# A kernel with a PEER expert mixer: one and a half heads of the quartered gather in each routing round instead of one

## What was changed

A routing round holds three sections of eight dots (half a head each) at three places of the round: ahead of the search for the first keys, behind the first search of pairs, and between the second search of keys and that of pairs. So heads 0 to 9 and the first half of head 10 lie in routing, and the table stage keeps the other half and heads 11 to 15, with 8, 18, 18, 18, 17 and 17 quads in place of 12 a head. PE combines each section one place later; the combine of a round's third section opens the next round. The result of block 0 is copied and stored in round 6 of routing, where `h` of block 1 is loaded too; both blocks use one PSUM tile. The loops over rounds are unrolled. In the dense stage the loads of `h` go from SP's queue to ACT's.

```diff
@@ -55,6 +55,8 @@
 CARRIED = 2 * HEADS
+PER_ROUND = 3
+IN_ROUTING = PER_ROUND * (NB - 1)
 NCHUNK = 4
...
@@ -843,10 +845,10 @@
-    def issue(self, pool, table, n, p):
+    def issue(self, pool, table, n, p, slots=range(TOPK)):
         free = self.slot_free if table is self.u else self.u_used
-        for j in range(TOPK):
+        for j in slots:
             pool.wait_ge(free, n * TOPK + (j + 1))
@@ -949,15 +951,21 @@
-    def stage(self, pool, n, p, b, in_block):
+    def stage(self, pool, n, p):
+        b, in_block = n // HEADS, n % HEADS
+        if in_block == 0:
+            pool.wait_ge(self.relaid, (b + 1) * 8 * 16)
         pool.tensor_copy(self.ring.wanted[:, p, :].rearrange("p (k g) -> p k g", g=4),
-                         self.picked[:, b, :, bass.ds(in_block * 4, 4)].rearrange("p g k -> p k g")
+                         self.picked[:, b, :, in_block * 4:in_block * 4 + 4].rearrange("p g k -> p k g")
                          ).then_inc(self.ring.staged, 1)
+        if (n, j) == (0, 0) or (n, j) == (HEADS, 0):
+            dve.wait_ge(self.h4_loaded, (n // HEADS + 1) * 4 * 16)
+            dve.wait_ge(self.relaid, (n // HEADS + 1) * 8 * 16)
         self.ring.dot(dve, n, j, self.h[:, j % 4, :], self.dots)
@@ -966,13 +974,15 @@
-    def weigh(self, dve, n, b, in_block, half):
+    def weigh(self, dve, n, half):
+        b, in_block = n // HEADS, n % HEADS
         of = slice(half * self.width, (half + 1) * self.width)
                           self.dots_gelu[:, of].rearrange("p (k g) -> p k g", g=4),
-                          self.weights[:, b, :, bass.ds(in_block * 4 + half * 2, 2)].rearrange("p g k -> p k g"),
+                          self.weights[:, b, :, in_block * 4 + half * 2:in_block * 4 + half * 2 + 2]
+                          .rearrange("p g k -> p k g"),
                           ALU.mult).then_inc(self.coef_ready, 1)
@@ -985,7 +995,7 @@
-    def combine(self, pe, n, k, y_ps, first=False, last=False):
+    def combine(self, pe, n, k, y_ps):
@@ -995,12 +1005,12 @@
                                 self.ring.slots[:, j, i * BANK:(i + 1) * BANK],
-                                start=(first and k == 0), stop=(last and k == 3))
+                                start=(n % HEADS == 0 and k == 0), stop=(n % HEADS == HEADS - 1 and k == 3))
         ins.then_inc(self.ring.slot_free, 4)
 def routing_block(nc, ga, y_ps, w_q, w_q_loaded, keysT, experts, gates, ident, eps, ss2, x1_dram, cond_dram,
-                  h_dram, hT_dram, experts_dram, gates_dram, g_norm2):
+                  h_dram, hT_dram, y_dram, experts_dram, gates_dram, g_norm2):
...
@@ -1072,13 +1083,24 @@
         spread_ready = sem("spread_ready")
+        y_copied = sem("y_copied_r")
+        y_stored = sem("y_stored_r")
         chainq = sem("chainq")
-        def half_slots(half):
-            return range(half * ga.width, (half + 1) * ga.width)
+        SWITCH = 2 * HEADS // PER_ROUND + 1
+        y_at = 2 * HEADS
+        def sections(b):
+            return range(PER_ROUND * (b - 1), PER_ROUND * b)
+        def slots_of(s):
+            return range((s % 2) * ga.width, (s % 2 + 1) * ga.width)
+        def fours_of(s):
+            return range((s % 2) * 2, (s % 2) * 2 + 2)
@@ -1114,29 +1136,30 @@
             ga.relay(sp, 1, experts_dram[1], gates_dram[1])
-            with sp.Fori(2, NB - 1) as b:
+            for b in range(2, NB):
                 store(b)
-                reload(b + 1)
-            store(NB - 1)
+                if b < NB - 1:
+                    reload(b + 1)
+                if b == SWITCH:
+                    sp.wait_ge(ga.ring.u_used, HEADS * TOPK)
+                    ga.load_h(sp, h_dram[1])
+            sp.wait_ge(y_copied, 1)
+            sp.dma_start(y_dram[0], y_sb).then_inc(y_stored, 16)
+            sp.wait_ge(y_stored, 16)
             sp.wait_ge(h_stored, 16 * NB)
             pool.iota(sixteen_i[:, :], pattern=[[1, TOPK]], base=0, channel_multiplier=0).then_inc(iota_done, 1)
-            pool.wait_ge(ga.relaid, 8 * 16)
-            def head(n, p):
-                ga.stage(pool, n, p, 0, n)
-                ga.ring.issue(pool, ga.ring.u, n, p)
-            with pool.Fori(0, HEADS // 2 - 1) as pair:
-                for p in range(2):
-                    head(pair * 2 + p, p)
-                    ga.ring.issue(pool, ga.ring.v, pair * 2 + p, p)
-            head(HEADS - 2, 0)
-            ga.ring.issue(pool, ga.ring.v, HEADS - 2, 0)
-            head(HEADS - 1, 1)
+            for n in range(IN_ROUTING // 2):
+                ga.stage(pool, n, n % 2)
+                ga.ring.issue(pool, ga.ring.u, n, n % 2)
+                ga.ring.issue(pool, ga.ring.v, n, n % 2)
+            n = IN_ROUTING // 2
+            ga.stage(pool, n, n % 2)
+            ga.ring.issue(pool, ga.ring.u, n, n % 2)
+            ga.ring.issue(pool, ga.ring.v, n, n % 2, slots_of(2 * n))
@@ -1170,24 +1193,35 @@
+            def gelu(s):
+                ga.gelu(act, s // 2, s % 2)
+            def diagonals(s):
+                for j in slots_of(s):
+                    ga.diagonal(act, s // 2, j)
             def round(b, more=True):
-                n = b - 1
+                s0, s1, s2 = sections(b)
+                if s0 > 0:
+                    diagonals(s0 - 1)
                 query(b, 1)
                     norm(b + 1)
-                ga.gelu(act, n, 0)
+                gelu(s0)
+                diagonals(s0)
                 spread_out(b, 0)
-                for j in half_slots(0):
-                    ga.diagonal(act, n, j)
+                gelu(s1)
                 if more:
                     turned(b + 1)
-                ga.gelu(act, n, 1)
+                diagonals(s1)
+                if s1 == y_at:
+                    act.wait_ge(ga.ring.slot_free, (HEADS + 1) * TOPK)
+                    act.copy(y_sb, y_ps[:, :, :].rearrange("p a n -> p (a n)")).then_inc(y_copied, 1)
                 if more:
                     query(b + 1, 0)
+                gelu(s2)
                 spread_out(b, 1)
                 softmax(b)
-                for j in half_slots(1):
-                    ga.diagonal(act, n, j)
...
@@ -1224,15 +1257,22 @@
-            def round(b, first=False, more=True):
+            def combine(s):
+                if s == y_at:
+                    pe.wait_ge(y_copied, 1)
+                for k in fours_of(s):
+                    ga.combine(pe, s // 2, k, y_ps)
+            def round(b, more=True):
+                s0, s1, s2 = sections(b)
+                if s0 > 0:
+                    combine(s0 - 1)
                 query(b, 1)
-                for k in (0, 1):
-                    ga.combine(pe, b - 1, k, y_ps, first)
+                combine(s0)
                 if more:
                     query(b + 1, 0)
-                for k in (2, 3):
-                    ga.combine(pe, b - 1, k, y_ps)
+                combine(s1)
...
@@ -1281,6 +1319,9 @@
                                 ).then_inc(scores_free, 1)
+            def choose_pairs(b, g):
                 pairs = top[:, :, :].rearrange("p (h i) k -> p i h k", i=2)
@@ -1335,13 +1376,21 @@
-            def gate(b):
+            def choose(b, g):
+                choose_keys(b, g)
+                choose_pairs(b, g)
+            def gate(b, section=None):
                 dve.tensor_tensor(best[:, :, :], best[:, :, :], over_heads, ALU.subtract).then_inc(less_max, 1)
+                if section is not None:
+                    ga.weigh(dve, section // 2, section % 2)
+                    if y_at in sections(b):
+                        dve.wait_ge(y_stored, 16)
                 decode(b, NG - 1)
@@ -1353,10 +1402,12 @@
-            def dots(n, half):
-                for j in half_slots(half):
-                    ga.dot(dve, n, j)
+            def dots(s):
+                for j in slots_of(s):
+                    ga.dot(dve, s // 2, j)
+            def weigh(s):
+                ga.weigh(dve, s // 2, s % 2)
@@ -1376,28 +1427,29 @@
             ga.fold_ident(dve, ident)
-            dve.wait_ge(ga.h4_loaded, 4 * 16)
-            dve.wait_ge(ga.relaid, 8 * 16)
             def round(b, more=True):
+                s0, s1, s2 = sections(b)
                 cq.round(False)
-                dots(b - 1, 0)
-                choose(b, 0)
-                ga.weigh(dve, b - 1, 0, b - 1, 0)
+                dots(s0)
+                choose_keys(b, 0)
+                weigh(s0)
+                choose_pairs(b, 0)
+                dots(s1)
                 if more:
                 decode(b, 0)
-                dots(b - 1, 1)
-                choose(b, 1)
-                ga.weigh(dve, b - 1, 0, b - 1, 1)
-                gate(b)
-            with dve.Fori(1, NB - 1) as b:
-                round(b)
-            round(NB - 1, more=False)
-def table_block(nc, ga, y_first_ps, experts, gates, ident, h_dram, y_dram, table_dram):
+                weigh(s1)
+                choose_keys(b, 1)
+                dots(s2)
+                choose_pairs(b, 1)
```

(99 more changed lines are left out.)

## The computation

```python
def peer_ffn(h, w_q, sub_keys, expert_u, expert_v):
    q = (hf @ w_q).reshape(T, PEER_HEADS, 2, D_HALF)
    s = jnp.einsum('thid,hind->thin', q, sub_keys)
    sv, si = lax.top_k(s, TOPK)
    cand = (sv[:, :, 0, :, None] + sv[:, :, 1, None, :]).reshape(T, PEER_HEADS, TOPK * TOPK)
    cidx = (si[:, :, 0, :, None] * N_KEYS + si[:, :, 1, None, :]).reshape(T, PEER_HEADS, TOPK * TOPK)
    top_s, pos = lax.top_k(cand, TOPK)
    eidx = jnp.take_along_axis(cidx, pos, axis=-1)
    gates = jax.nn.softmax(top_s.astype(jnp.float32), axis=-1).astype(h.dtype)
    ...
    def apply_block(args):
        hb, eb, gb = args
        u = expert_u[eb]
        act = jax.nn.gelu(jnp.einsum('thkd,td->thk', u, hb)) * gb
        return jnp.einsum('thk,thkd->td', act, expert_v[eb])
```

## Baseline

| | before |
|---|---|
| median of three executions | 3191.52 us (3189.22 to 3194.77) |
| profiled execution, time and span | 3187.92 us, span 3186.2 us |
| PE, DVE, ACT, POOL busy | 78%, 72%, 19%, 58% of the span |
| quartered dots on `h` (L860), first and last start | 730.5 and 1648.1 us |
| PE's wait for the first `u_tile` of the dense stage | 35.8 us |
| PE busy from 1700 to 3170 us (dense stage) | 1436.37 of 1470 us, granted clock 0.99 |

### Profiler output for the unedited kernel

One profiled execution on the slowest core, in us unless ns is written; L12 is line 12 of the kernel. 1 busy time (PEld: TensorE's weight loads), 2 busy tenths in 40 slices (PEclk: granted clock), 3 DMA queues, 4 the chain that ended last, 5 costly groups with the idle time before them and its releaser, 6 DMA issues. The chain is left out here.

```text
span 3186.2 us, 36838 instructions
## 1 busy us (share of the span) xinstructions
PE 2484.7 (78%) x10823; PEld 1479.4 (46%) x10823; DVE 2296.1 (72%) x5560; ACT 615.7 (19%) x1137; POOL 1839.6 (58%) x1833
## 2 busy tenths in 40 slices
PE   6779898474775753354345999999999999999994
PEld 1356565173554531233223555555555555555552
DVE  0089898557999996898854767766777767666766
ACT  1021212211222212233320111111111111111113
POOL 0077767205555555777774666665666666666661
PEclk9889999787888876777777999999999999999997
DMA  9600002127777677999999999999999999999994
GB/s 342 239 1 0 0 0 109 76 67 259 270 271 288 247 261 241 414 402 400 408 413 357 411 369 414 365 411 371 414 405 371 413 367 415 367 415 365 415 403 159
DMA packets 291084, 949.20 MB, mean 298 GB/s; under 512 B 29773, under 2 KB 67201, under 8 KB 288440
## 3 DMA queue, kind: packets, MB, share of 16 engines
q0 software_dynamic: 185376, 675.36, 54.6%
q1 hardware_dynamic: 105624, 272.80, 22.4%
HBM read 904.77 MB, written 43.28 MB: 298 GB/s over the span
## 5 line engine op out<-in xcount | busy, mean ns | idle before, releaser
L852 POOL DMA_INDIRECT slots<-in_expert_v,wanted x640 | 776.1, 1213 | 394.2 <-issue 173.5
L852 POOL DMA_INDIRECT slots<-in_expert_u,wanted x640 | 725.8, 1134 | 464.0 <-issue 179.2
L1742 PE MATMUL s_dense_ps<-hT_d,uT 128*128 128x384 f32 x2048 | 683.6, 487 | 0.0
L1751 PE MATMUL y_dense_ps<-v_tile,coef_dense 128*128 128x512 f32 x1536 | 680.5, 592 | 1.5 <-DVE coef_dense L1806 1.5
L895 DVE SCALAR_TENSOR_TENSOR y_all<-slots,coef_d,y_all 128x1024 f32<-128x1024 f32 x384 | 495.2, 1290 | 30.1 <-DVE coef_dense L1806 13.5
L1742 PEld LDWEIGHTS s_dense_ps<-hT_d,uT 128*128 128x128 f32 x2048 | 380.2, 191 | 238.9 <-issue 2.3
L860 DVE CUSTOM_DVE_ANT_0 slots<-slots,h_d 128x1024 f32<-128x1024 f32 x384 | 447.3, 1223 | 23.4 <-DVE coef_dense L1806 15.6
L1751 PEld LDWEIGHTS y_dense_ps<-v_tile,coef_dense 128*128 128x128 f32 x1536 | 281.9, 190 | 308.7 <-issue 306.1
L860 DVE CUSTOM_DVE_ANT_0 slots<-slots,h 128x1024 f32<-128x1024 f32 x256 | 299.5, 1224 | 70.2 <-DMA slots<-in_expert_u,wanted 65.1
L1700 ACT COPY uT<-uT_ps 128x512 f32<-128x512 f32 x256 | 149.4, 583 | 669.6 <-PE uT_ps L1734 669.6
L1532 PE MATMUL table_ps<-hot 128*128 128x128 f32 x768 | 115.8, 308 | 187.8 <-DVE hot L1559 182.6
(11 more groups left out here) (204 smaller groups left out, 2370.2 us busy)
## 6 DMA issues: line engine op xcount, KB each, us to landing
u_tile<-in_expert_u SPq DMA_DIRECT2D x128, 512.0 KB, 8.7
v_tile<-in_expert_v SPq DMA_DIRECT2D x128, 512.0 KB, 6.9
table_scratch<-part SPq DMA_DIRECT2D x4, 6144.0 KB, 20.4
g_tile<-table_scratch SPq DMA_DIRECT2D x64, 384.0 KB, 9.7
w_ada_sb<-in_w_ada SPq DMA_DIRECT2D x8, 2048.0 KB, 13.9
slots<-in_expert_u,wanted POOLq DMA_INDIRECT x640, 8.8
slots<-in_expert_v,wanted POOLq DMA_INDIRECT x640, 8.8
w_out_sb<-in_w_ada SPq DMA_DIRECT2D x4, 2048.0 KB, 15.0
```

The costliest lines, as they stand in the source:

```text
L852: pool.indirect_dma_start(self.slots[:, j, :], None, table, bass.IndirectOffsetOnAxis(ap=self.wanted[:, p, j:j + 1], axis=0)).then_inc(sel ...
L1742: ins = pe.matmul(s_ps[:, :], uT[:, s % 2, t, :], hT[:, t, :], start=(t == 0), stop=(t == DT - 1))
L1751: ins = pe.matmul(y_ps[d][i][:, :], coef[:, s % 2, d * P:(d + 1) * P], v_tile[:, s % RING, i * BANK:(i + 1) * BANK], start=first, stop=last)
```

## Timing with the edit

Run time stayed within half a per cent, down by 0.34%.

The changed kernel took 3181.84 us (median; 3175.03 to 3185.41), the kernel before 3191.52 us. The ratio is 0.9966, 95% interval 0.9957 to 0.9975: 10 us faster, where 62 us were forecast. The profiled execution has a span of 3173.3 us, against 3186.2 before: 12.9 us less, 3 us more than the medians differ by.

What follows compares the result with a forecast made beforehand. Routing rounds were taken as bound by DVE, the table stage by DMA. Added dots +64, waits +20, table stage -143 and dense stage -3, about -62 us, gave 3130 us, 8 in 10 between 3098 and 3162.

Steps and rivals of the forecast that it cites:

- The forecast of the table stage: Table stage, from DVE's end of routing work to the dense stage: 485 us before, 342 us after, 143 us less.
- 3 us for an earlier start of the dense stage: Dense stage: starts perhaps 3 us sooner, as loads of h leave the queue ahead of its first tiles; length unchanged.
- The forecast of DVE's added work: Seven routing rounds: 7 x 8 more dots at a spacing of 1.15 us, 64 us more.
- the 3 us of waiting in each round: Routing rounds: slots turning one and a half times a round make DVE wait for u rows, 20 us in all.
- The rival: Routing rounds: sixteen slots and one gather stream can't turn one and a half times under about 87 us; no chance given.
- The named way to end slower: Routing: combines behind queries free slots late, 20 us u-row wait a round, routing 204 us longer, near 3250 us; slower 0.06.

## Looking back

### Why the prediction was wrong

**The forecast of the table stage was right.** It counted 21 us of start, 24 us for half a head and eight quads, five heads of 54 us and an end of 27 us, 143 us less than before, and 3 us for an earlier start of the dense stage. Measured, the stretch from routing's last gate to the first transpose of the dense stage fell from 496.8 to 351.4 us, by 145.4. The parts are less exact than their sum. The start took 10.8 us, not 21, as DVE's idle time there was 8.9 us in place of 19.4; half a head and eight quads took 24.0 us, as forecast; the five heads took 277 us, not 270; the end, up to DVE's first operation of the dense stage, took 28.5 us for the 27. The dense stage's first transpose came 0.3 us sooner behind that operation, not 3. So part of the hit is luck: a start 10 us too long in the forecast stood against heads 7 us too short and 3 us that did not come. The rest of the kernel kept its length, 1479.5 us for 1479.8.

**The forecast of DVE's added work was right.** The 56 added dots at 1.15 us are 64 us; DVE's busy time in the seven rounds grew by 65.8 us.

**The step that failed was the 3 us of waiting in each round, 20 us in all, set down for u rows (the gathered rows that the dots read).** The idle time of DVE grew by 66.4 us, and the u rows had no part in it: DVE waited 16.8 us for them, 16.2 before. 71.1 us went to a wait that the kernel before had as good as never (0.3 us in its table stage, none in routing): DVE, about to multiply a section's gelu by the gates, waited for ACT. Of the six such waits three, in rounds 2, 4 and 6, took 20 to 22 us each. I asked when slots come free and rows land, and never followed ACT's queue.

**The main cause of the small gain is the place of the query on PE and of the gelu on ACT.** A round now holds three sections of eight dots. The change puts the combine of the third at the head of the next round, ahead of the query. In rounds 2, 4 and 6 that combine waits for its v rows (PE's wait is 20.97, 19.73 and 19.41 us), so the query's last matmul ends 32 us into round 4; ACT, which takes its instructions in order, waits for it (34.7 us in round 4); and the 0.21 us gelu of the round's first section, whose dots had been done for 29 us, stands behind. With only PE's query put back ahead of that combine, the gelu's wait fell to 8.1 us, the seven rounds from 611.3 to 562.3 us and the kernel to 3125.85 us, 0.9818 of the time before (0.9795 to 0.984). With only the gelu moved ahead of the query's copies on ACT, the wait vanished, the rounds took 568.8 us and the kernel 3138.91 us (0.9852, 0.9834 to 0.987). Two edits on two engines, each at one link of the same chain, give back 49.0 and 42.5 us in routing, where the overrun of the forecast was 48 us.

**The rival, that the ring of sixteen slots can't turn faster, explains the smaller part.** With the gelu early, 23.8 us of the 71.1 came back as waits for u rows; with the query first, 11.9 us did (28.7 for 16.8). The 562.3 us of that run are 19 us over seven rounds of the old length and eight more dots each (68.4 + 9.2 us), close to the 20 us that the forecast had set down for waiting; 11.9 us of it are added waits for u rows and 8.1 us the one wait for a gelu that was left. With the query first the kernel took 3125.85 us, where the forecast for the change was 3130.

**The named way to end slower had the first link of the chain and the wrong end.** The forecast's case for a slower kernel was that combines behind the queries free the slots late, and that every round might lose 20 us to u rows. The slots did come free late: ahead of round 4 the u gathers waited 10.8 us for a combine that PE did behind a query (it ran that query from 955.0 us and the combine from 974.1). But what that made late were v rows; behind them stood the next round's query, and behind that a gelu. DVE did not wait for u rows. With the query put first in the round, so that the leftover combine comes later still, the kernel was fastest.

**Where the v rows lose their time.** Ahead of round 4 the v gathers of the third section were issued from 986.8 us on, 10 us after the last of their dots (976.5 us), behind eight u gathers which had waited 10.8 us for slots. Gathers issued by sections of eight, meant to cure that, made it worse: POOL's waits for combines rose from 81.2 to 201.9 us in routing, the gelu's wait to 140.8 us, and the kernel took 3244.66 us, slower than before (1.0169, 1.015 to 1.0189), because each section's v gathers then stand behind u gathers that wait for a late combine, and do so in each of rounds 2 to 7. An order that issues these v rows earlier without that was not tried, so that their late issue starts the chain is read from the trace and not shown by a run.

**PE's clock explains little of it.** The granted clock was 0.76 in routing after 0.81, but the query's 128 matmuls took 14.86 us in round 4 at 0.98, and 14.6 us in the last round of the kernel before at 1.00. The last sixteen matmuls of the combine ahead of that query ran at 0.50 (1.2 GHz) after PE had waited 19.7 and then 4.0 us, and took 3.64 us; in a stretch at 1.00 sixteen such matmuls took 1.92 us. That is 1.7 us of the 20.

### What to carry to other kernels

When work is put at the head of a loop's round on one engine, follow every engine whose next instruction waits on what now stands behind it, and there the small instructions that merely come later in its queue: here a 0.21 us gelu held DVE for 20 us. An allowance for a resource (slots, bandwidth) doesn't cover that; write down for each engine the order of one round and the time each item becomes ready, and do it for every round of the pattern's period, since with one and a half heads a round only every second round is bad. Where an instruction's inputs are ready early, put it ahead of the one that waits for a long chain, and put the start of the long chain ahead of anything that waits for DMA.

### What the runs showed of the hardware

Gathers that POOL issues while DVE does dots take longer to issue. POOL's gathers in round 4 of the changed kernel (start us, us); the round's eight dots run from 991.3 to 1000.6 us:

```profile
990.51 0.94 POOL L854 DMA_INDIRECT slots<-in_expert_v,wanted  x1 [0.31 <-issue]
...
995.96 1.98 POOL L854 DMA_INDIRECT slots<-in_expert_v,wanted  x1 [0.30 <-issue]
998.24 1.99 POOL L854 DMA_INDIRECT slots<-in_expert_v,wanted  x1 [0.30 <-issue]
1000.53 0.93 POOL L854 DMA_INDIRECT slots<-in_expert_v,wanted  x1 [0.30 <-issue]
1001.77 0.93 POOL L854 DMA_INDIRECT slots<-in_expert_v,wanted  x1 [0.30 <-issue]
```

A gather's issue takes 0.93 to 0.94 us with no dot beside it, and 1.60 to 1.99 us for the four that were issued from 991.76 to 998.24 us, while the dots ran; the first one after the last dot takes 0.93 us again. In the next dots, from 1037.2 to 1046.6 us, two gathers of 0.94 us stand among four of 1.84 to 1.98 us, so not each is caught; the last of the four, at 1046.53 us, runs beside the multiplication of `h` (L1293), which also has two inputs in SBUF. The Trainium skill, "SBUF — State Buffer", section "SBUF: two separate sides", says that DVE and GpSimd share a pair of ports with an exclusive lock, which a DVE operation with two SBUF inputs can hold against a GpSimd operation that reads SBUF. The trace agrees so far as it goes: the dots read two tensors in SBUF, and in these two stretches every gather of 1.6 us or more stands beside a dot or that multiplication. That the issue of a gather reads SBUF is not seen in a trace, and no run here measured what the longer issues cost the kernel.
